# Selected attention of a two-layer kernel: the ring of attention units by pairs, with twelve projection products per pair

**Profile.** One profiled execution on the slowest core, in us unless ns is written; L12 is line 12 of the kernel. 1 busy time (PEld: TensorE's weight loads), 2 busy tenths in 40 slices (PEclk: granted clock), 3 DMA queues, 4 the chain that ended last, 5 costly groups with the idle time before them and its releaser, 6 DMA issues.

```text
span 1539.2 us, 19760 instructions
## 1 busy us (share of the span) xinstructions
PE 1519.5 (99%) x7600; PEld 1251.8 (81%) x7600; DVE 702.9 (46%) x1191; ACT 604.1 (39%) x935; POOL 680.1 (44%) x303
## 2 busy tenths in 40 slices
PE   8999999999999999999999999999999999999998
PEld 7877966868888888888888888888878888888887
DVE  4258855384334226656565004650026237355733
ACT  6353255574332316222212114522253443447552
POOL 6423465235555545534343444443432344445232
PEclk9999999999999999999999999999999999999999
DMA  7314211102333332332322224534421222332121
GB/s 247 125 56 129 91 55 49 42 16 68 103 90 94 116 110 69 110 109 82 109 82 109 92 100 54 107 91 108 115 93 44 100 82 83 104 112 99 40 95 60
DMA packets 148486, 140.03 MB, mean 91 GB/s; under 512 B 10512, under 2 KB 121104, under 8 KB 148284
## 3 DMA queue, kind: packets, MB, share of 16 engines
q1 hardware_dynamic: 144196, 132.95, 29.5%
q10 hardware_dynamic: 4216, 6.05, 1.2%
HBM read 135.78 MB, written 3.21 MB: 90 GB/s over the span
## 4 chain that ended last, share of the span: by engine, by line
PE 92%; ACT 3%; DVE 3%; POOL 1%; issue 1%; DMA 0%; ACTq 0%; DVEq 0%; POOLq 0%
PE banks L800 88%; PE banks L829 2%; PE banks L988 1%; POOL w_lo L644 1%; PE banks L1449 0%; DVE xs L2265 0%; ACT w_hi L1633 0%; DMA vec_rows<-in_norm_a 0%; ACT junk L1682 0%; ACT k L2106 0%; POOL stick_a L681 0%; ACT junk L1930 0%; DVE head_ms L2715 0%; DVE resid L2512 0%; ACT h_hi L1713 0%
## 5 line engine op out<-in xcount | busy, mean ns | idle before, releaser
L624 POOL TENSOR_TENSOR w_lo<-raw,w_hi 128x2048 fp32r<-128x2048 f32 x103 | 476.7, 4628 | 579.2 <-ACT w_hi L1633 579.2
L800 PE MATMUL banks<-h_hi,w_hi 128*128 128x512 f32 (+1 forms) x904 | 350.6, 388 | 1.8 <-DVE h_lo L2272 0.9
L800 PE MATMUL banks<-h_hi,w_lo 128*128 128x512 f32 (+1 forms) x904 | 340.7, 377 | 0.0
L800 PE MATMUL banks<-h_lo,w_hi 128*128 128x512 f32 (+1 forms) x904 | 340.4, 377 | 0.0
L1633 ACT ACTIVATE w_hi<-raw 128x2048 fp32r<-128x2048 f32 (+2 forms) x123 | 233.1, 1895 | 207.7 <-PE banks L800 196.9
L800 PEld LDWEIGHTS banks<-h_hi,w_hi 128*128 128x128 f32 x904 | 170.1, 188 | 41.3 <-issue 9.9
L800 PE MATMUL banks<-w_hi,h_hi 128*128 128x512 f32 (+1 forms) x544 | 199.9, 367 | 0.0
L800 PE MATMUL banks<-w_hi,h_lo 128*128 128x512 f32 (+1 forms) x544 | 198.3, 364 | 0.0
L800 PE MATMUL banks<-w_lo,h_hi 128*128 128x512 f32 (+1 forms) x544 | 198.2, 364 | 0.0
L800 PEld LDWEIGHTS banks<-h_hi,w_lo 128*128 128x128 f32 x904 | 169.8, 188 | 32.0
L800 PEld LDWEIGHTS banks<-h_lo,w_hi 128*128 128x128 f32 x904 | 170.1, 188 | 28.7
(11 more groups left out here) (348 smaller groups left out, 2329.7 us busy)
## 6 DMA issues: line engine op xcount, KB each, us to landing
raw<-in_w_in SPq DMA_DIRECT2D x56, 512.0 KB, 3.8
raw<-in_w_ffn_in SPq DMA_DIRECT2D x44, 512.0 KB, 4.9
raw<-in_w_in_a SPq DMA_DIRECT2D x32, 512.0 KB, 5.7
raw<-in_w_ffn_out SPq DMA_DIRECT2D x22, 512.0 KB, 3.9
raw<-in_w_ple_gate SPq DMA_DIRECT2D x16, 512.0 KB, 4.4
raw<-in_w_in_b SPq DMA_DIRECT2D x16, 512.0 KB, 4.5
raw<-in_w_out SPq DMA_DIRECT2D x8, 512.0 KB, 4.0
raw<-in_w_out_a SPq DMA_DIRECT2D x8, 512.0 KB, 4.3
```

Source lines behind the costliest of these rows:

```text
L624: pool.tensor_tensor(slot_of(w_lo, slot), slot_of(raw, slot), slot_of(w_hi, slot).bitcast(F32), ALU.subtract).then_inc(lo_made, 1)
L800: return pe.matmul(out, lhsT, rhs, start=start, stop=stop, **kw)
```

**Timings so far.**

| | us |
|---|---|
| median of 3 runs | 1542.07 |
| the runs | 1541.12, 1542.07, 1543.02 |
| the profiled execution's own time | 1540.93 |
| its span on the core | 1539.2 |
| the stage of selected attention in it, first logits to last output loads | 187.97 to 272.3 |

**Reference program.**

```python
k_sel = min(TOPK_MAX, seq // 4)
...
    score = jnp.where(admissible[None], score, -jnp.inf)
    _, idx = lax.top_k(score, k_sel)
...
    logits = jnp.einsum('bqhd,bqkhd->bhqk', aq_b, kg).astype(jnp.float32) * HEAD_DIM ** -0.5
    bias = rel_bias[rel_bucket(idx - qpos[None, :, None])]
    logits = logits + jnp.transpose(bias, (0, 3, 1, 2)).astype(jnp.float32)
    logits = jnp.where(valid[:, None], logits, -jnp.inf)
    p = jax.nn.softmax(logits, axis=-1).astype(vg.dtype)
    return jnp.einsum('bhqk,bqkhd->bqhd', p, vg)
```

```python
SPLIT_SIZES = (A_DIM, A_DIM, A_DIM, IDX_HEADS * IDX_DIM, IDX_DIM, IDX_HEADS,
               B_DIM, B_DIM, B_DIM, C_DIM, N_BRANCH * D_MODEL)
```

**Change tried.** The ring goes by pairs: 16 pairs and 19 steps in place of 32 units and 36 steps. A step has, on PE: transposes of the first unit of the pair two steps back; logits of this step's pair; outputs of the pair three steps back; transposes of the second unit of the pair two steps back; twelve matmuls of the projection (slab s lies in steps 4s to 4s+3). `probT` gets a third buffer, so the copy of unit n waits for the outputs of unit n-3. ACT and DVE do per step what they did in two, and `beside` once at its end. POOL's quarters stand behind offsets u%8 = 3, 4, 5, 6.

```diff
-BESIDE_A = [("bqk", s, 8 * s, 8) for s in range(4)]
+PAIRS_A, LAG_PAIR_T, LAG_PAIR_OUT = 16, 2, 3
+BESIDE_A = [("bqk", s, 4 * s, 4) for s in range(4)]
...
+    probT_a = probT + [arena("probT_third", 90, S)]
...
-            s, quarter = u // 8, u % 8 - 2
+            s, quarter = u // 8, u % 8 - 3
...
-                             probT[b][:, kt * P:(kt + 1) * P], kt == 0, kt == t, skip_group_check=True)
+                             probT_a[(n + b) % 3][:, kt * P:(kt + 1) * P], kt == 0, kt == t, skip_group_check=True)
...
-        for step in range(32 + LAG_OUT):
-            if step < 32 and step % 2 == 0:
-                pair_logits(step)
-            if step >= 33:
-                first_rows_of_bv(*((0, 3), (3, 6), (6, 8))[step - 33])
-            if 0 <= step - LAG_T < 32:
-                u = U_A + step - LAG_T
-                attn_transposes(u, prob[u % 4], head_and_tile(u - U_A)[1] + 1)
-            if step > LAG_OUT and step % 2 == 1:
-                pair_outputs(step - LAG_OUT - 1)
+        def unit_transposes(n):
+
+            u = U_A + n
+            attn_transposes(u, prob[u % 4], head_and_tile(n)[1] + 1)
+
+        for step in range(PAIRS_A + LAG_PAIR_OUT):
+            turned_pair = step - LAG_PAIR_T
+            if 0 <= turned_pair < PAIRS_A:
+                unit_transposes(2 * turned_pair)
+            if step < PAIRS_A:
+                pair_logits(2 * step)
+            if step >= LAG_PAIR_OUT:
+                pair_outputs(2 * (step - LAG_PAIR_OUT))
+            if 0 <= turned_pair < PAIRS_A:
+                unit_transposes(2 * turned_pair + 1)
+            if step >= PAIRS_A:
+                first_rows_of_bv(*((0, 3), (3, 6), (6, 8))[step - PAIRS_A])
             products_beside(BESIDE_A, step)
...
+        def copy_unit(n):
+
+            u, words = U_A + n, (head_and_tile(n)[1] + 1) * P
+            act.wait_ge(at_tr, u + 1)
+            act.wait_ge(at_out, U_A + max(0, n - 2))
+            act.activation(probT_a[n % 3][:, 0:words], banks[:, 6, 0:words], ACT.Copy).then_inc(at_trc, 1)
+
+        for step in range(PAIRS_A + LAG_PAIR_OUT):
+            for m in range(2):
+                if 0 <= step - LAG_PAIR_T < PAIRS_A:
+                    copy_unit(2 * (step - LAG_PAIR_T) + m)
+                if step < PAIRS_A:
+                    n = 2 * step + m
+                    exponents(U_A + n, prob[(U_A + n) % 4], (head_and_tile(n)[1] + 1) * P)
+            if (step - LAG_PAIR_OUT) % 4 == 3 and step >= LAG_PAIR_OUT:
+                pair = (step - LAG_PAIR_OUT) // 4
                 act.wait_ge(at_out, U_A + 8 * pair + 8)
                 act.activation(ya_hi[:, pair * S:(pair + 1) * S], banks[:, 7, :], ACT.Copy).then_inc(at_hi, 1)
             beside(BESIDE_A, step, empty_a)
...
+        for step in range(PAIRS_A + LAG_PAIR_OUT):
+            for n in (2 * step, 2 * step + 1):
+                if step < PAIRS_A:
+                    unit_minimum(n)
+                if 1 <= n <= 2 * PAIRS_A:
+                    unit_scaled(n - 1)
+            if (step - LAG_PAIR_OUT) % 4 == 3 and step >= LAG_PAIR_OUT:
+                pair = (step - LAG_PAIR_OUT) // 4
                 output_lo(5 + pair, banks[:, 7, :], ya_hi, ya_lo, pair)
             beside(BESIDE_A, step, empty_a)
```

More of the change, by code:

```diff
@@ L2410, in _, with unit_minimum, unit_scaled @@
         empty_a = {("bqk", s): to_T(bqkT, scale=0.125 if s < 2 else 1.0) for s in range(4)}
[L2411 to L2424, removed]
+        def unit_minimum(n):
+            u, words = U_A + n, (head_and_tile(n)[1] + 1) * P
+            dve.wait_ge(at_log, u + 1)
+            dve.wait_ge(at_tr, u - 3)
+            dve.wait_ge(offset_made, n + 1)
+            dve.tensor_tensor_reduce(out=prob[u % 4][:, 0:words], in0=banks[:, 4 + u % 2, 0:words], in1=offset[n % 2][:, 0:words], scale=-1.0,
+                                     scalar=3.0e38, op0=ALU.add, op1=ALU.min,
+                                     accum_out=negmax[:, word_of(u):word_of(u) + 1]).then_inc(at_neg, 1)
+        def unit_scaled(n):
+            normalise(U_A + n, prob[(U_A + n) % 4], (head_and_tile(n)[1] + 1) * P)
+        for step in range(PAIRS_A + LAG_PAIR_OUT):
[6 more added lines that the diff above has]
+                pair = (step - LAG_PAIR_OUT) // 4
                 output_lo(5 + pair, banks[:, 7, :], ya_hi, ya_lo, pair)
```

**Estimate beforehand.** PE, busy 99% of the span, bounds the kernel through its queue and waits. Switches -2.6, slabs 1 to 3 +3.6, slab 0 +2.3 and last pairs +0.1 give +3.4 us: 1545.5 us, own range 1542.8 to 1548, stated range 1540.0 to 1548.5.

**Effect.** Run time stayed within half a per cent, up by 0.26%.

| us | before | changed |
|---|---|---|
| median on the same chip, 8 runs each | 1542.12 (1541.12 to 1543.11) | 1545.6 (1544.96 to 1548.42) |
| ratio of the changed kernel, with its 95% interval | | 1.0026 [1.0017, 1.0035] |
| the profiled execution's own time | 1540.93 | 1546.12 |
| its span | 1539.2 | 1544.4 |
| the stage, from the first logits load to the product load behind the last outputs | 187.97 to 272.58 = 84.61 | 187.74 to 275.66 = 87.92 |

It is slower, by 0.26%; 1545.5 was forecast. All times are us.

A forecast was written before the change was run, and what follows sets the result against it.

The forecast's parts named there:

- the order on PE: PE's loads in the stage: 13 fewer changes of tile shape at 0.20 us each, 2.6 us off PE.
- slabs 1 to 3, waits: PE reaches the outputs of 8s at 12.3 us instead of 11.1: 1.2 lost per slab, 3.6 in all.
- slab 0, waits: First slab, no earlier heads but no slack: late copies and minima make PE lose 2.3 us.
- last pairs: End of the stage: 0.1 us added for the same wait on ACT's copy.
- The chain in slabs 1 to 3: ACT's late split delays POOL's quarters and offsets, DVE's minima, exponents and ya_lo: outputs at 12.3 us, PE alone 11.1.
- The switch price: A change of tile shape between PE's loads costs about 0.20 us, 0.31 against 0.10 for a plain follow.
- The new neighbours: Three load successions on PE absent from the trace, each taken as a 0.31 us switch; logits to outputs also a switch.
- the ring rides over the late split: Rival, chance 0.15: the chain ends before PE, only the saved switches are left, 1539.5 us.
- bank 6 becomes a limit: Rival, chance 0.12: the single bank for a pair's transposes also limits the ring, 1549.5 us.
- one of the two waits goes: Rival, chance 0.15: one of two PE waits per slab vanishes, 1540.5 to 1542.8 us.
- Hidden: Raw loads and bqkT copies cost nothing; PE's gain or loss in the stage reaches the end whole, 1.3 us slack kept.

The follow-up runs named there:

- experiment 7: The changed kernel itself, measured once more without any edit: 1546.46 us, ratio 1.0032 to the kernel before.
- experiment 1: Changed kernel with ACT's hi split and POOL's quarters put back at their old, earlier places: 1538.9 us, ratio 0.9981 to the kernel before.
- experiment 6: As experiment 1, but the twelve products cut into two blocks of six with the outputs behind the first: 1541.29 us, ratio 1.0000 to the kernel before.
- experiment 5: As experiment 1, but with two buffers for the turned probabilities in place of three: 1550.78 us, ratio 1.0051 to the kernel before.
- experiment 4: Kernel before, its old order kept, with only ACT's hi split and POOL's quarters moved later as in the change: 1554.41 us, ratio 1.0086.
- experiment 3: Changed kernel with POOL's quarters one offset later still, the split left late on ACT: 1539.58 us, ratio 0.9986 to the kernel before.

**Why the prediction was right.**

The sign came out of the mechanism that was forecast. The agreement of the time to 0.1 is luck: both terms were too small, the gain by 0.4 and the loss by 1.0, so that +4.0 stood where +3.4 was forecast, and the medians, which scatter by more than this difference, happened to lie 3.5 apart (4.95 in experiment 7).

| term | predicted | measured | from |
|---|---|---|---|
| the order on PE | -2.6 | -3.0 | experiment 1 against before, to the copy of the bv slab |
| slabs 1 to 3, waits | 3 x 1.2 = 3.6 | 3 x 1.46 = 4.4 | changed kernel against experiment 1, from logits load to logits load |
| slab 0, waits | 2.3 | 2.6 | the same |
| last pairs | 0.1 | 0 | the same |
| sum | +3.4 | +4.0 | |

- *The chain in slabs 1 to 3* was right to a fifth of a us at every link. Counted from the load at 211.07: POOL free of the split at 5.1, measured 216.25, 5.2; offset 13 done at 9.55, measured 9.67; outputs of unit 8 at 12.3, measured 12.48. PE alone would be there at 11.1; experiment 1 shows 220.80-209.75 = 11.05. The small lateness at each link went straight into the wait: 1.43 in this slab. By kind, in the gaps between loads over the same gaps in experiment 1: 0.46 before the logits (0.3 was forecast), 0.95 before the outputs (0.9). This is the larger of the two mis-sized terms: three slabs and slab 0 together lost 7.0 and not 6.0.
- *Slab 0*: 1.9 to the logits of unit 6 (1.7 forecast), 0.4 to those of unit 8 (0.4), 0.3 at the transposes of unit 5 (0.2).
- *The switch price* was a little too small. "A switch thus costs about 0.20" was a difference of two follow times in the earlier trace rows; the stop behind products, with 0.36 of idle in the same rows, served only as an upper bound. Measured, thirteen stops cost 0.23 each. The count, 13 fewer, held. That the place of the last outputs "is the same" does not hold for six products of bv, which now stand behind them; they cost the same there (experiment 6).
- *The new neighbours* cost what was assumed. Logits to outputs is a full stop: 0.63 from load to load behind two tiles, the same as logits to transposes had been in the earlier trace rows, 0.33 idle. By the Trainium skill (TensorEngine Tiling (Array Packing), Key Properties) it had to be one, since the tiling mode changes, and the trace agrees.
- *The rivals.* That the ring rides over the late split: no, PE was idle for 6.2 in the stage. What spoke for it (4.91 of waiting on POOL without harm) was rightly held to prove nothing: POOL's wait stood ahead of the split. That bank 6 becomes a limit: not with three buffers; with two it is one, in every pair (experiment 5). That one of the two waits goes: no, both came.
- *Hidden*: raw loads and the bqkT copies cost nothing in experiment 1, where PE waits for none of them, and the gains and losses reached the next stage whole, as the copy of the bv slab shows.
- *The expectations* failed most in experiment 4, by the length of its waits and the clock behind them, and in experiment 6, where the price of a stop was put too high. In experiment 5 the waits were 1.4 longer in sum than expected. In experiment 3 the time was 1539.58 against 1540.5; the wait in slab 0 was 0.8 against 0.7, and two small ones came that were not expected.

**What to carry to other kernels.**

A rewritten order is several edits, even in one diff: here the one that was meant gained 3.0 and another, a helper call that now stands at the end of a pair, so that the split comes two units later, lost 7.0. For each instruction that moves later, ask what is queued behind those that wait for it; an idle engine protects nobody whose work stands behind the waiting one, and moving the waiting piece one place down in its queue can be the whole cure. Where two terms of a sum are of about one size and opposite sign, price them apart, by an experiment if there is one, since a total that fits says little of either. And where an order changes, end the window at an instruction that stands behind the same work in both kernels.

**What the hardware showed that was not expected.**

Waits of some two us can cost more than themselves. In experiment 4 PE was busy 1.88 of four us, all at full granted clock, and in the next four, busy 3.90, it was granted 0.57. In the changed kernel's profiled execution it was 0.64 behind four us with 2.25 busy, and in the one before 1.00 behind four us with 2.50 busy in the same place of the program. The single waits of 0.3 to 1.1 that the change itself made left the clock at 1.00 in the whole stage. The busy share alone does not tell it: in experiment 4 PE was also busy only 2.11 of the four us from 198, and was granted 1.00 in the next four. Where the line between these lies, the runs here don't settle.
